# Keys and values of the sparse attention made by head pairs on chip, with the attention of each own query tile between their products

### Which function is being tuned?

```
xn = rms_norm(x, norm_mix)                       # all T rows
q, k, v, q_idx, k_idx, w_idx = splits of xn @ w_in   # 8 heads of 128; index heads 16 of 64
q = rms_norm(q, qnorm); k = rms_norm(k, knorm)   # by head
logits    = einsum('bthd,bsd->bths', q_idx, k_idx)
idx_score = einsum('bth,bths->bts', w_idx, relu(logits))
sel       = top 256 visible keys of each query by idx_score
p         = softmax(q . k[sel] * 128**-0.5)      # by head
y_a       = p @ v[sel]
h = x + concat(y_hgrn, y_a) @ w_out, then cross-attention and a squared-ReLU MLP
```

### What was edited?

`stage_rows` replaces `stage_kv`: it normalizes, transposes and stores the rows and makes the index keys, and makes no keys or values. Its x tiles have four buffers in place of two, its transposes two sets of banks, and its queue on GpSimd loads the query stage's weights. `stage_idx` also transposes the mask, behind its own products. `stage_pairs` replaces `stage_att`: for each of 4 head pairs it reads all transposed rows again (8 blocks of 2 MB), makes keys and values of the two heads (16 matmuls of 512 columns for each of 32 tiles), keeps them on chip, and places the scores, exps, mask products and value products of the own query tile whose keys are complete into the slots between those products, two slots a row tile, in items of 4 key blocks. The weights of a pair are loaded in column slices of 256; those of the recurrent heads come in while it runs, the last behind the last key and value product.

```diff
+    es_w, es_w2 = contextlib.ExitStack(), contextlib.ExitStack()
+    Wh = [sb("Wh0", [128, KC, 512], BF16, es_w)]
+    p_w = [wsem(f"kv_pair_w{i}") for i in range(4)]
     es_idx, es_att = contextlib.ExitStack(), contextlib.ExitStack()
     kidxT = [sb(f"kidxT{v}", [128, T], BF16, es_idx) for v in range(2)]
-    def stage_kv():
+    qidxT = sb("qidxT", [128, 8, OWN], BF16, es_idx)
+    w_own = sb("w_own", [128, 8, 16], F32, es_idx)
+    def stage_rows():
         es = contextlib.ExitStack()
-        psb, ptp = banks(es, 5, 3)
-        W = [sb(f"Wa{i}", [128, KC, 512], BF16, es) for i in range(4)]
+        (IK, IK1), ptp = banks(es, 2, 4)
+        IKs = (IK, IK1)
         Wik = sb("Wik", [128, KC, 128], BF16, es)
         gain_b = sb("gain_b", [128, D], F32, es)
-        gK_b = sb("gK_b", [128, 128], F32, es)
-        xst = [sb(f"xst{i}", [128, D], F32, es) for i in range(2)]
+        xst = [sb(f"xst{i}", [128, D], F32, es) for i in range(4)]
         xnT = [sb(f"xnT{i}", [128, KC, 512], BF16, es) for i in range(2)]
-        Kst = [sb(f"Kst{i}", [128, 8, 512], BF16, es) for i in range(2)]
-        Vst = [sb(f"Vst{i}", [128, 8, 4, 129], BF16, es) for i in range(2)]
...
         def run_pool():
-            for i, c0 in enumerate((C_AK, C_AK + 512, C_AV, C_AV + 512)):
-                wload(W[i][:, :, :], w_in, c0, 512, w_in_sem[i])
             for half in range(2):
-                wload(Wik[:, :, half * 64:(half + 1) * 64], w_in, C_IK, 64, w_in_sem[4])
...
         def run_sp():
-            brow(gain_b[:, :], norm_mix[0:1, :], gains_in)
-            brow(gK_b[:, :], knorm[0:1, :], gains_in)
             for t in range(NT + 4):
                 if t < NT:
-                    if t >= 2:
-                        sp.wait_ge(rn.st, rn.done(t - 2))
-                    sp.dma_start(out=xst[t % 2][:, :], in_=xs[t * 128:(t + 1) * 128, :]).then_inc(x_in[t % 2], 16)
+                    if t >= 4:
+                        sp.wait_ge(rn.st, rn.done(t - 4))
+                    sp.dma_start(out=xst[t % 4][:, :], in_=xs[t * 128:(t + 1) * 128, :]).then_inc(x_in[t % 4], 16)
+                if t == 0:
+                    brow(gain_b[:, :], norm_mix[0:1, :], gains_in)
                 if t >= 4 and (t - 4) % 4 == 3:
-                    sp_stores((t - 4) // 4)
+                    b = (t - 4) // 4
+                    sp.wait_ge(xT_act, 4 * b + 4)
+                    sp.wait_ge(xT_dve, 4 * b + 4)
+                    sp.dma_start(out=xnTs[b], in_=xnT[b % 2][:, :, :].rearrange("p c t -> p (c t)")).then_inc(xn_out[b % 2], 16)
 
         def pe_rows(t):
 
             pe.wait_ge(rn.st, rn.done(t))
             for g in range(2):
-                if t:
-                    pe.wait_ge((xT_act, xT_dve)[g], t)
+                if t >= 2:
+                    pe.wait_ge((xT_act, xT_dve)[g], t - 1)
                 for q in range(8):
                     c = g * 8 + q
-                    i = pe.transpose(out=ptp[g][:, q * 128:(q + 1) * 128], in_=rn.xn[t % 3][:, c * 128:(c + 1) * 128],
+                    i = pe.transpose(out=ptp[2 * (t % 2) + g][:, q * 128:(q + 1) * 128], in_=rn.xn[t % 3][:, c * 128:(c + 1) * 128],
                                      identity=ident[:, :])
                 i.then_inc(xnT_pe, 1)
...
         def pe_index(b):
             if b == 0:
...
+                pe.wait_ge(ik_in, 32)
+            if b >= 2:
+                pe.wait_ge(ik_act, b - 1)
+                pe.wait_ge(ik_dve, b - 1)
+            pe.wait_ge(xT_act, 4 * b + 4)
+            pe.wait_ge(xT_dve, 4 * b + 4)
+            proj(IKs[b % 2][:, :], lambda c: Wik[:, c, :], lambda c: xnT[b % 2][:, c, :]).then_inc(ik_pe, 1)
 
         def run_pe():
...
+            for t in range(NT + 1):
+                if t < NT:
+                    pe_rows(t)
+                if t and t % 4 == 0:
+                    pe_index(t // 4 - 1)
...
         def run_act():
...
+            for t in range(NT + 2):
+                if t < NT:
...
         run_act()
         run_dve()
...
+        barrier([(s, 64) for s in xn_out])
         es.close()
 
...
+    es_qw = contextlib.ExitStack()
+    Wb = [Wh[0]] + [sb(f"Wb{i}", [128, KC, 512], BF16, es_qw) for i in range(1, 4)]
+    Wiw = sb("Wiw", [128, KC, 16], BF16, es_qw)
+    q_w = [wsem(f"q_w{i}") for i in range(5)]
+    stage_rows()
 
 
     QT = sb("QT", [128, 8, OWN], BF16, es_att, "right")
...
         gQ_b = sb("gQ_b", [128, 128], F32, es)
         xnT = sb("xnTq", [128, KC, OWN], BF16, es)
         hn = HeadNorm("q", es, gQ_b[:, :], 8)
...
-        def run_pool():
-            wload(W[0][:, :, :], w_in, C_AQ, 512, w_in_sem[0])
-            wload(W[1][:, :, :], w_in, C_AQ + 512, 512, w_in_sem[1])
-            wload(Wiw[:, :, :], w_in, C_IW, 16, w_in_sem[4])
-            wload(W[2][:, :, :], w_in, C_IQ, 512, w_in_sem[2])
-            wload(W[3][:, :, :], w_in, C_IQ + 512, 512, w_in_sem[3])
 
...
         es.close()
 
     stage_q()
+    es_qw.close()
 
 
     NKB = [4 * (i + 1) for i in range(8)]
     MB0 = [sum(NKB[:i]) for i in range(9)]
...
+    maskT = sb("maskT", [128, MB0[8], 128], BF16, es_att, "right")
+    def load_pair(p):
+        for k, c0 in enumerate((C_AK, C_AV)):
+            wload(Wh[0 if p % 2 == 0 else 3][:, :, k * 256:(k + 1) * 256], w_in, c0 + p * 256, 256, p_w[p])
 
...
         hw = [sb(f"hw{i}", [128, NBIS + 2], F32, es) for i in range(2)]
         kb_in, prep, ds_pool = wsem("ix_kbias_in"), sem("ix_prep"), sem("ix_dsign")
         lg_pe, relu_act, sum_pe, acc_dve, bis = sem("ix_logit_pe"), sem("ix_relu"), sem("ix_sum_pe"), sem("ix_acc"), sem("ix_bisect")
+        mT_pe, mT_act = sem("ix_maskT_pe"), sem("ix_maskT_act")
+        MT = [LG[i][:, 0:512].bitcast(BF16) for i in range(2)]
+        tile_of = [i for i in range(8) for _ in range(NKB[i])]
         order = list(range(8))
         units, u0 = [], [0]
         for i in order:
...
             act.wait_ge(prep, n + 3)
 
         def run_pool():
+            load_pair(0)
             for o, i in enumerate(order):
                 if o >= 2:
                     pool.wait_ge(sum_pe, u0[o - 1])
...
                 if n + 2 < N:
                     pe_logit(n + 2)
                 pe_sum(n)
+            for g in range(MB0[8] // 8):
+                pe.wait_ge(bis, NB * (tile_of[8 * g + 7] + 1))
+                if g >= 2:
+                    pe.wait_ge(mT_act, g - 1)
+                for q in range(8):
+                    m = pe.transpose(out=MT[g % 2][:, q * 128:(q + 1) * 128], in_=mk[:, 8 * g + q, :], identity=ident[:, :])
+                m.then_inc(mT_pe, 1)
 
         def run_act():
             for n in range(N):
                 (i, c0, wd), h = units[n // 16], n % 16
                 act.wait_ge(lg_pe, n + 1)
                 act.activation(out=R[n % 4][:, 0:wd], in_=LG[n % 2][:, 0:wd], func=AF.Relu, scale=absw[:, i, h:h + 1]).then_inc(relu_act, 1)
+            for g in range(MB0[8] // 8):
+                act.wait_ge(mT_pe, g + 1)
+                act.copy(out=maskT[:, 8 * g:8 * g + 8, :], in_=MT[g % 2].rearrange("p (k t) -> p k t", k=8)).then_inc(mT_act, 1)
 
...
+    def stage_pairs():
         es = contextlib.ExitStack()
...
+        ps, _ = banks(es, 8, 0)
+        KV, S, PV = ps[0:2], ps[3:6], ps[6:8]
+        TB = ps[2][:, :].bitcast(BF16)
+        W = [Wh[0], Wh[3]]
+        NP, NV, LA = 4, 40, 2
+        KT = sb("KT", [128, 2, T], BF16, es)
+        V = sb("V", [128, NV, 2, 129], BF16, es)
+        xT = [sb(f"xTp{i}", [128, KC, 512], BF16, es) for i in range(2)]
+        kn = sb("knp", [128, 8, 2, 128], BF16, es)
+        kss, krs = sb("kss", [128, 4, 2], F32, es), sb("krs", [128, 4, 2], F32, es)
+        gK_b = sb("gK_b", [128, 128], F32, es)
+        ptb = [sb(f"ptb{i}", [128, 512], BF16, es) for i in range(3)]
+        ptm = [sb(f"ptm{i}", [128, 512], BF16, es) for i in range(3)]
+        yab = [sb(f"yab{i}", [128, 2, 128], BF16, es) for i in range(2)]
+        yat = [sb(f"yat{i}", [128, 2, 128], BF16, es) for i in range(2)]
         rs = [sb(f"rs{i}", [128, 1], F32, es) for i in range(4)]
...
+        xn_in = [sem(f"p_xn_in{i}") for i in range(2)]
+        y_out = [sem(f"p_y_out{i}") for i in range(2)]
+        g_in, fill = sem("p_gain_in"), sem("p_fill")
+        kv_pe, ksq, krt, kst, v_act = (sem(f"p_{n}") for n in ("kv_pe", "headsq", "headrstd", "headnorm", "v_act"))
+        tb_pe, tb_dve = sem("p_T_pe"), sem("p_T_dve")
+        s_pe, exp_act, m_dve, pv_pe, rs_dve, y_act = (sem(f"p_{n}") for n in ("s_pe", "exp", "mask_dve", "pv_pe", "recip", "y_act"))
+        NG = NP * 32
+        items = [(p, i, hh, g) for p in range(NP) for i in range(8) for hh in range(2) for g in range(i + 1)]
         N = len(items)
+        at = {}
+        n = 0
+        for P in range(8 * NP):
+            cnt = 2 * (P % 8 + 1)
+            for q in range(cnt):
+                at.setdefault(8 * P + 9 + q * 8 // cnt, []).append(n)
+                n += 1
+        SLOTS = 8 * (8 * NP) + 16
+        kT_slot = {8 * B + 8: B for B in range(8 * NP)}
```

(287 more changed lines are left out.)

142 lines of the change are left out of this document (30 added, 112 removed).

### What did one profiled run look like?

The page is one execution under the profiler, slowest core; times in us unless marked ns, Lnnn a source line. Parts: engine busy times, 40 slices in busy tenths (PEclk is TensorE's granted clock), DMA queues, the critical chain, the costliest instruction groups (busy, mean ns, idle before and its releaser), DMA issues.

```text
span 3496.6 us, 48150 instructions; the slowest of 8 cores (3437.2 to 3496.6 us)
## 1 busy us (share of the span) xinstructions
PE 2857.7 (82%) x16824; PEld 1418.2 (41%) x16824; DVE 1516.5 (43%) x2365; ACT 1274.2 (36%) x2508; POOL 309.7 (9%) x340
## 2 busy tenths in 40 slices
PE   2999997098888506666999899749769999999999
PEld 1454453043222105553555455424334444444444
DVE  2344442022899994442444344412632424334355
ACT  2344442026877505663444344401631121111111
POOL 0000000004220000000212222200000000000000
PEclk9999999599989858998999999879989999999999
DMA  9446353900000009212511821174345253443533
GB/s 178 106 112 166 112 137 88 136 1 2 1 1 1 1 0 173 83 59 76 103 52 52 148 76 52 25 222 75 61 57 87 50 97 62 84 84 62 97 50 119
DMA packets 164968, 274.96 MB, mean 79 GB/s; under 512 B 28672, under 2 KB 134272, under 8 KB 152704
## 3 DMA queue, kind: packets, MB, share of 16 engines
q0 software_dynamic: 105328, 118.14, 22.4%
q1 hardware_dynamic: 59408, 153.76, 14.4%
HBM read 343.81 MB, written 46.20 MB: 112 GB/s over the span
## 4 chain that ended last, share of the span: by engine, by line
PE 61%; DVE 16%; ACT 8%; DMA 5%; issue 5%; SPq 3%; POOLq 1%; DVEq 0%; another core or an unknown queue 0%; POOL 0%; ACTq 0%
PE ps L213 56%; DVE junkb L628 8%; ACT ptb L783 3%; SPq L449 2%; DVE A L1183 2%; DMA Wh<-w_in 1%; DMA Wa<-w_in 1%; DMA Wu<-w_up 1%; POOLq L95 1%; PE ps L751 1%; DVE ptm L811 1%; ACT lf L1066 1%; PE pt L284 1%; DVE st L633 1%; PE at_s L737 1%
## 5 line engine op out<-in xcount | busy, mean ns | idle before, releaser
L213 PE MATMUL ps<-Wh,Wh 128*128 128x512 bf16 x3584 | 780.5, 380 | 47.8 <-DMA Wh<-yTs 45.1
L1769 DVE TENSOR_TENSOR hres<-ps,hres 128x512 f32<-128x512 f32 x512 | 353.1, 691 | 541.1 <-PE ps L213 477.1
L213 PEld LDWEIGHTS ps<-Wh,Wh 128*128 128x128 bf16 x3584 | 351.1, 98 | 472.0 <-issue 53.1
L213 PE MATMUL ps<-Wa,xnT 128*128 128x512 bf16 x2048 | 462.4, 385 | 33.9 <-DMA Wa<-w_in 33.9
L1618 ACT ACTIVATE hx<-ps 128x512 f32<-128x512 f32 x128 | 76.4, 597 | 712.7 <-PE ps L213 712.7
L597 ACT ACTIVATE R<-ix_lg,absw 128x1024 bf16<-128x1024 f32 (+1 forms) x320 | 301.9, 1055 | 76.2 <-PE ix_lg L567 68.2
L213 PE MATMUL ps<-Wh,xnTh 128*128 128x512 bf16 x1280 | 292.4, 382 | 36.1 <-DMA xnTh<-xnTs 24.5
L213 PEld LDWEIGHTS ps<-Wa,xnT 128*128 128x128 bf16 x2048 | 200.8, 99 | 271.3 <-issue 48.4
L213 PE MATMUL ps<-xnTh,Wh 128*128 128x128 bf16 (+1 forms) x2048 | 291.0, 299 | 17.2 <-ACT kk L1047 17.2
L628 DVE TENSOR_SCALAR_CACHE_REDUCE junkb<-acc,st 128x512 bf16<-128x512 f32 (+7 forms) x112 | 292.4, 2611 | 12.8 <-DVE st L633 0.5
L213 PE MATMUL ps<-Wh,Wu 128*128 128x512 bf16 x1024 | 224.1, 381 | 20.1 <-DMA Wu<-w_up 20.1
(11 more groups left out here) (205 smaller groups left out, 2813.7 us busy)
## 6 DMA issues: line engine op xcount, KB each, us to landing
xst<-xs SPq DMA_DIRECT2D x32, 1024.0 KB, 8.1
xnTh<-xnTs SPq DMA_DIRECT2D x16, 2048.0 KB, 8.1
Wh<-w_down POOLq DMA_DIRECT2D x64, 512.0 KB, 9.1
xnTs<-xnT SPq DMA_DIRECT2D x8, 2048.0 KB, 12.6
Wh<-w_in POOLq DMA_DIRECT2D x8, 2048.0 KB, 43.8
Wh<-w_up POOLq DMA_DIRECT2D x8, 2048.0 KB, 21.3
Wu<-w_up POOLq DMA_DIRECT2D x8, 2048.0 KB, 21.1
Vs<-Vst SPq DMA_DIRECT2D x8, 1032.0 KB, 13.3
```

The source lines that it names most:

```text
L213: i = pe.matmul(ps, lhs(c), rhs(c), start=(c == 0), stop=(c == n - 1))
L1769: dve.tensor_tensor(out=hres[:, qt, n * 512:(n + 1) * 512], in0=ps[3 + d % 3][:, :], in1=hres[:, qt, n * 512:(n + 1) * 512], op=ALU.add).t ...
```

### What were the times without the change?

| | us |
|---|---|
| time, median of 3 runs | 3506.7 (3506.37 to 3516.28) |
| profiled execution: its own time | 3498.6 |
| profiled execution: span of its slowest core | 3496.6 |
| first stage (rows, keys, values), in the trace | 0 to 603 |
| queries | 603 to 819 |
| index scores and threshold | 819 to 1318 |
| attention, the first 18 us of it the mask's transposes | 1318 to about 1592 |
| busy over the span: PE, DVE, ACT | 82%, 43%, 36% |

### What was expected?

It took transfers to bound the rows stage and TensorE the pair stage: 240 + 160 + 508 + 668 = 1576 us against 1592, about 16 to 25 us less, so 3482 us, range 3425 to 3545.

### Did it help?

About level: a run takes 0.47% less time than it did.

The changed kernel takes 3485.9 us (median; the kernel before 3505.3 in the same comparison), a ratio of 0.9953 with a 95% interval of 0.9932 to 0.9974: faster by 0.5%. The prediction was 3482 us, range 3425 to 3545, faster with a chance of 0.6. The profiled execution took 3485.0 us, its slowest core's span is 3483.4. Some executions of every kernel here were disturbed by a lower granted clock on one die; no ratio uses them.

What follows compares the result with a forecast made beforehand.

Steps and rivals of the forecast that it cites:

- 508 for the index stage: Index stage: gains the last mask tile's transposes, all cold, so 508 us for 499.
- 668 for the pairs: Pair stage: 581 us of matmuls, 75 for ScalarE's pace and key transpose waits, 12 for start and end.
- Rows, 240 us: First stage: 48 MB transferred beside the query weights takes 240 us; ScalarE's steps, 4.6 us a tile, about 150.
- nearly idle: First stage: TensorE nearly idle for its 240 us, which eats most of what the overlap gives.
- Queries, 160 us: Query stage: loses the 104 us wait for own rows sharing DMA engines with 8 MB of weights; 216 falls to 160.
- The matmuls of the pair stage, 581 us: Pair stage: 437 us of key and value products plus 144 of 2,624 short matmuls, if TensorE never waits.
- Stalls, 75 us: Pair stage: 75 us added for ScalarE near TensorE's pace in last query tiles and key transposes waiting for norms.
- The wait of the key transposes for the norm of the tile just made: Pair stage: each key transpose waits about 1.5 us for the newest tile's norm, 32 times.
- The other part, 27 us: Pair stage: ScalarE at 90% of TensorE's pace in a pair's last query tiles; 27 us of the 75.
- The strongest other way: Pair stage: TensorE waits on ScalarE and VectorE in tiles with four or more items; stage 720 us, kernel 3540.

### Why was the prediction right?

**The main cause.** The change regroups keys, values and attention, and loads the query stage's 8 MB of weights early. The regrouping, with all that comes with it, gains no time, and the early load is the whole gain. With the weights loaded in the query stage again and all else as changed, the kernel took 3508.3 us, 1.0031 (1.0010 to 1.0051) of the kernel before, and its recurrent heads started at 1596.5 us, as before the change (1597.5). With them loaded during the rows stage it took 3485.9, 0.9953 (0.9932 to 0.9974), and they started at 1575.0. Over all eight cores the heads start on average at 1590.2 us before, at 1593.8 with the weights put back and at 1572.4 as changed. So the regrouping alone makes the kernel slower, by 0.3%. The early load lengthens the rows stage by 37.8 us and shortens the query stage by 62.9. What it would be worth in the old kernel, without the regrouping, was not measured.

**Where the gain of the regrouping went.** The attention did become cheap. By itself it held its stage for 279.9 us, 18 of them the mask's transposes, and leaving it out of the pair stage takes only 153.3 us off. That is 127 us less, of which the index stage takes back 7, as it now holds the mask's transposes. What took the rest back is the row work (norm, transposes, index keys). It used to run under the key and value products, with TensorE full; now it stands alone, and even without the query weights it takes 206.7 us, with TensorE half idle (55% busy from 100 to 200 us). The old first stage took 603.1 us with rows, keys and values. The rows stage without the query weights and the pair stage without the attention, which then makes keys and values only, take 206.7 + 523.8 = 730.5 us, which is 127 us more. With the query stage 5.3 us shorter than before and the pair stage 3.2 us shorter than with the early load, the differences sum to the 1.0 us by which the recurrent heads of the kernel with the weights put back start earlier than those of the kernel before. These are sums over measured stages; no run puts the row work back under the products.

The loss would be larger but for the start of the old stage. At its steady pace, 16 us a row tile, 32 tiles are 511 us, so some 92 us of the 603.1 were a slow start. In it TensorE waited 33.9 us for the 8 MB of key and value weights, 20.1 us for a normalized row and 12.9 for normalized keys, and ran at a lower clock, as a window of the kernel before shows (window and its length, busy us and instructions of PE, PEld, DVE, ACT and POOL, granted clock, DMA share, GB/s):

```profile
50.00:100.00 50.00, 27.71 (x148) 13.36 (x146) 12.75 (x25) 17.53 (x65) 0.00 (x0) 0.80 1.06 150
```

The pair stage has its first weights from the index stage, where the DMA engines have nothing else to do.

**The stages.** The forecast was 240 us for rows, 160 for queries, 508 for the index stage and 668 for the pairs, 1576 in all; the profile has 244.5, 147.3, 506.1 and 677.1, 1575.0 in all. The forecast measured the old sum at 1592, to the last attention work; the next stage's first instruction stands at 1597.5. The forecast gain of 16 to 25 us is 22.5 at that mark and 19.4 in the time. That the sum agrees to 1 us is in part luck: the four errors are +4.5, -12.7, -1.9 and +9.1 us and cancel, and inside the pair stage two larger errors, told below, largely cancel as well.

**Rows, 240 us, by transfer and not by ScalarE.** The forecast put the stage at its transfers, rows beside query weights, above 150 us of ScalarE's steps. This was right: the stage's chain of waits lies 58.2% on the x transfers, the DMA share was 1.05 and more from 100 to 200 us, and ScalarE, 54% busy in that window, waited for x. That ScalarE's steps alone would take 150 us was not tested; without the query weights the stage took 206.7 us. By that trace 19.1 us are a wait that the forecast did not have: TensorE stands before the first index-key product until its small weight slice lands, 21.4 us in the changed kernel, and transposes nothing meanwhile. In the kernel without the query weights the DMA engines stood nearly still right behind it, from 55 to 70 us. The forecast also called TensorE nearly idle in this stage; it was busy 38% of it (83.7 of 220 us).

**Queries, 160 us: 12.7 too many.** The forecast had the stage lose its wait for own rows that share the DMA engines with the weights. The wait fell from 104.3 to 31.9 us, and with the weights loaded there again it was 90.7, so the cause was right.

**The matmuls of the pair stage, 581 us: too few.** The forecast took 0.213 us for each of 2,048 key and value products and 0.055 for each of 2,624 short matmuls. The pace of products that never wait is 0.216 us (64 in 13.98 us, the last one's end included, in the pair stage without attention), so 2,048 take 442 us for 437. The waits of TensorE in the profile sum to 66.9 us and the stage to 677.1, which leaves about 610 us for matmuls, seams between the groups, barrier and store. The trace has TensorE busy for 603.9 us of the stage, 23 more than forecast.

**Stalls, 75 us: the two parts of it fared differently.** The wait of the key transposes for the norm of the tile just made, forecast at 1.5 us 32 times or 48 us, was 40.2 us in 31 waits, and moving the transposes one slot later took 39.1 us off the stage. That part was right to 8 us, and it was avoidable: with it gone the kernel takes 3436.5 us. The other part, 27 us for ScalarE being near TensorE's pace where a pair's last query tiles have most items, was mis-sized: the waits for mask products, exps and outputs sum to 9.8 us. ScalarE, forecast at about 470 us of work, was busy for 341.5 of 674.1 us, and waited for TensorE 62.4 us at the exps. So the matmuls took 23 us more and these stalls 17 less than forecast.

**The strongest other way**, a pair stage of 720 us because short items make TensorE wait on ScalarE and VectorE, did not come: with all the attention left out the pair stage was 153.3 us shorter, which is about its 2,368 short matmuls at 0.055 us (130 us), 17 us of longer waits for the norm and 10 us of waits of its own, less 5 us by which the waits for row blocks grew.

One more figure bears on the load of the own rows. After the change it moved 3.67 MB, in pieces of about 254 bytes, in 32.4% of a 50 us window, which is 227 GB/s of DMA time. The loads and stores of the first stage before, nearly all in pieces of 512 bytes or more, moved 14.96 MB in 59.6% of 100 us, 251 GB/s. The Trainium skill's page DMA: Bandwidth & Descriptors, section Specifications, gives 512 bytes as the least transfer for full rate. The traces agree in direction, with a loss of a tenth against the first stage before and of three tenths against the 321 GB/s of the plain transfers in the rows stage after; no run changes the size of the pieces alone.

### What carries over to other kernels?

Before work is moved out of a stage, ask what it was hiding. Here the key and value products hid the row work, and what TensorE saved in one stage it spent idle in the one left behind. A change that does several things should be measured with its cheapest part undone: moving five load instructions back removed the whole gain. And where an in-order engine turns round a result of the item just made, put one more independent group of work in between before anything larger is tried: one slot, 1.7 us of products, was worth about twice the gain of the whole regrouping and the early load together.

### What did the runs show of the hardware?

- Loads that also convert f32 weights to bf16 were dear in DMA time here. Over 0 to 250 us of the changed kernel, 8.98 MB of them (by what lands) took 33.2% of the DMA engines' time, 108 GB/s; 51.97 MB of plain loads and stores took 64.8%, 321 GB/s. Counted by the f32 bytes read the first figure is 216 GB/s. The converting loads also come in smaller packets (0.6 KB on average against 6.4) and through another queue, and no run separates the three; the own rows, in smaller packets still but not converted, reached 227 GB/s.
- Yet 8 MB of them cost a stage whose DMA engines were full only 37.8 us, about half of their share of DMA time: that is 83 us with the small index-key slice and some 74 without it (5.0% of 190 us where it is alone). The stage without them left the DMA engines partly idle: their share was 0.64 from 50 to 100 us and 0.76 from 150 to 200.
- The same weights next to 4 MB of own rows held TensorE for 104.3 us before the change and 90.7 with the load put back; the own rows alone held it for 31.9.
- In the rows stage TensorE, with gaps of 1.7 to 11 us before most tiles, was granted 0.64 of full speed on average from 100 to 250 us; in the pair stage, nearly full, 1.00 from 1100 to 1500 us. The 16 transposes of a row tile took 1.87 us behind such a gap, at a granted clock of 0.50 (145.2 to 147.0 us), the level of 1.2 GHz, and 1.06 us right behind a group of index-key products, at 1.00 (166.4 to 167.6 us), that of 2.4 GHz. In the first 50 us the row reads 1.00 although the transposes took 1.87 us.
